# Two more adaLN groups mixed on VectorE, and router logits taken from the raw residual

**Trace summary.** The page is one execution under the profiler, slowest core; times in us unless marked ns, Lnnn a source line. Parts: engine busy times, 40 slices in busy tenths (PEclk is TensorE's granted clock), DMA queues, the critical chain, the costliest instruction groups (busy, mean ns, idle before and its releaser), DMA issues.

```text
span 1319.6 us, 24586 instructions
## 1 busy us (share of the span) xinstructions
PE 1195.2 (91%) x10260; PEld 704.6 (53%) x10260; DVE 483.8 (37%) x1279; ACT 322.7 (24%) x719; POOL 123.1 (9%) x188
## 2 busy tenths in 40 slices
PE   4788998889999899899979999999999997699987
PEld 2346544447885454654547743555564445475544
DVE  1355211358003522721128865431641115651113
ACT  1240111340123621211125311320311114411113
POOL 2000110220000000111120000000012120011111
PEclk9898999899999999899989999999899997899998
DMA  9999999899426882298979863432789987469983
GB/s 352 401 421 421 405 410 421 302 388 312 178 80 247 291 334 100 88 409 348 404 273 402 329 264 128 133 123 96 303 350 369 413 325 309 193 252 356 385 357 136
DMA packets 89708, 389.56 MB, mean 295 GB/s; under 512 B 10456, under 2 KB 38604, under 8 KB 53240
## 3 DMA queue, kind: packets, MB, share of 16 engines
q1 hardware_dynamic: 71568, 336.61, 65.3%
q0 software_dynamic: 17456, 51.07, 10.6%
q10 hardware_dynamic: 568, 0.23, 0.1%
HBM read 370.96 MB, written 27.96 MB: 302 GB/s over the span
## 4 chain that ended last, share of the span: by engine, by line
PE 75%; DMA 11%; DVE 5%; issue 2%; SPq 2%; ACT 2%; POOL 1%; POOLq 0%; DVEq 0%; ACTq 0%
PE bank L520 69%; DMA sb_ring<-in_w_ada 3%; PE bank L1016 3%; SPq L478 2%; DMA slot_out<-sb_arena,sb_homes 2%; DMA sb_ring<-in_w_exp_down 2%; DMA sb_arena<-token_rows,sb_rows 2%; DMA sb_arena<-slot_out,sb_slots 2%; POOL sb_arena L2230 1%; PE bank L1034 1%; PE bank L1067 1%; DMA slot_out<-sb_arena 1%; DVE sb_xT L2092 1%; PE bank L942 1%; ACT sb_hT L1277 0%
## 5 line engine op out<-in xcount | busy, mean ns | idle before, releaser
L520 PE MATMUL bank<-sb_ring,sb_arena 128*32 128x256 f32 (+1 forms) x6112 | 449.6, 428 | 20.2 <-DMA sb_ring<-in_w_exp_down 10.6
L520 PEld LDWEIGHTS bank<-sb_ring,sb_arena 128*32 128x32 f32 x6112 | 212.8, 111 | 199.5 <-issue 109.8
L520 PE MATMUL bank<-sb_arena 128*128 128x128 f32 (+11 forms) x776 | 142.0, 363 | 12.2 <-DVE sb_arena L1938 8.0
L520 PE MATMUL bank<-sb_ring,sb_hT 128*128 128x256 f32 x624 | 142.3, 390 | 6.0 <-ACT sb_hT L1277 6.0
L520 PEld LDWEIGHTS bank<-sb_ring,sb_hT 128*128 128x128 f32 x624 | 121.6, 196 | 28.4 <-issue 10.6
L520 PEld LDWEIGHTS bank<-sb_arena 128*128 128x128 f32 (+2 forms) x776 | 104.0, 196 | 46.1 <-issue 12.9
L2039 DVE TENSOR_TENSOR sb_arena<-sb_arena,bank 128x256 f32<-128x256 f32 x40 | 16.8, 421 | 248.5 <-PE bank L520 248.5
L520 PE MATMUL bank<-sb_arena,sb_ring 128*128 128x384 f32 (+2 forms) x288 | 93.9, 501 | 0.9 <-ACT sb_arena L1334 0.9
L520 PE MATMUL bank<-sb_hT,sb_ring 128*128 128x384 f32 x256 | 84.9, 494 | 2.6 <-ACT sb_hT L1277 2.6
L520 PE MATMUL bank<-sb_ring,sb_cond 128*2 128x512 f32 x576 | 71.8, 617 | 7.8 <-DMA sb_ring<-in_w_ada 7.5
L2046 DVE COPY sb_arena<-bank 128x512 f32<-128x512 f32 x40 | 27.7, 691 | 135.6 <-PE bank L520 135.6
(11 more groups left out here) (333 smaller groups left out, 1116.1 us busy)
## 6 DMA issues: line engine op xcount, KB each, us to landing
sb_ring<-in_w_ada SPq DMA_DIRECT2D x96, 1024.0 KB, 10.6
sb_ring<-in_w_exp_gate SPq DMA_DIRECT2D x60, 1024.0 KB, 10.8
sb_ring<-in_w_exp_up SPq DMA_DIRECT2D x60, 1024.0 KB, 12.7
sb_ring<-in_w_exp_down SPq DMA_DIRECT2D x60, 1024.0 KB, 14.6
sb_ring<-in_w_mlstm_in SPq DMA_DIRECT2D x12, 1024.0 KB, 9.5
token_rows<-sb_arena POOLq DMA_DIRECT2D x12, 512.0 KB, 4.5
slot_out<-sb_arena POOLq DMA_DIRECT2D x9, 512.0 KB, 8.8
sb_scratch<-in_w_exp_gate SPq DMA_DIRECT2D x4, 1024.0 KB, 8.0
```

Of the source, the lines that this page charges most:

```text
L520: return pe.matmul(out, lhsT, rhs, start=first, stop=last)
```

**Timings so far.**

| quantity | value |
|---|---|
| time, median of 3 (lowest to highest) | 1317.56 us (1310.33 to 1317.65) |
| profiled execution: its own time / its span | 1321.33 us / 1319.6 us |
| TensorE (PE) matmul busy | 1195.2 us, 91% of the span |
| VectorE (DVE) busy | 483.8 us, 37% |
| ScalarE (ACT) busy | 322.7 us, 24% |
| mean DMA rate | 295 GB/s |
| chain that ended last, by engine | PE 75%, DMA 11%, DVE 5%, issue 2%, ACT 2% |

**Computes.**

```python
for i in range(DEPTH):                       # 4; mixers: pooling, mLSTM, attention, pooling
    mod = ada_mod(c, w_ada[i], b_ada[i])     # silu(c) @ w + b: six vectors of 1024; c_ctx for context
    h = modulate(rmsnorm(x, norm_mix[i]), mod[:, 0], mod[:, 1])      # h * (1 + scale) + shift
    y = mixer(h)
    x = x + mod[:, None, 2] * y
    h = modulate(rmsnorm(x, norm_ffn[i]), mod[:, 3], mod[:, 4])
    x = x + mod[:, None, 5] * moe(h, w_router, b_router, w_exp_gate[i], w_exp_up[i], w_exp_down[i])

def moe(h, w_router, b_router, wg, wu, wd):  # 16 experts in 4 groups, the 2 best of the best group
    scores = sigmoid(h @ w_router)
    ...
```

**Modification.** Group 10 takes the place of group 9 in attention's q projection, group 9 that of group 8 in attention's input projection; group 8 is mixed by VectorE between the residual chunks of layer 1's output projection, group 11 between those of layer 2's. In layers 1 to 3 the router logits are computed from `xT`, before the norm is known, with router weights that were multiplied by the modulation's amplitude (`w_ra`); the scale `rstd` is applied to the finished logits, and the shift's share, `shift @ w_router`, is computed in the mixer and added as a row. The scaling of `hT`, its shift and its transposes are split into two halves, the second behind the choice of experts. The counts of picks take 5 matmuls (9 before). The mix weights `comb` are computed later.

```diff
+TURNS = [0, 2, 4, 1, 3, 5]
...
+        in_values = [[(view(9240, 2048), 0, 2048)], [(view(3072, 2048), 0, 2048)]]
         in_keys = [[(view(5568, 2048), 0, 2048)], [(view(7616, 2048), 0, 2048)]]
         in_latents = [[(hflat[:, 0:2048], 0, 2048)], [(hflat[:, 2048:3072], 0, 1024), (view(0, 1024), 1024, 2048)]]
-        ACC = {4: in_squares, 8: in_keys, 9: in_latents}
+        ACC = {4: in_squares, 8: in_values, 9: in_keys, 10: in_latents, 11: in_keys}
         MIXED = tuple(ACC)
-        BESIDE = {c: (10, (c - 4) // 2) for c in range(4, 20, 2)}
-        COLUMNS_BESIDE = {21: 10}
+        ADA_OUTPUT = [(), (8,), (11,), ()]
...
-        ADA_MIXER = [(), (5, 6, 7), (10,), ()]
-        ADA_WINDOW = [(3,), (), (11,), ()]
+        ADA_MIXER = [(), (5, 6, 7), (), ()]
+        ADA_WINDOW = [(3,), (), (), ()]
...
+                    mixed_units(8, 2 * i, 2 * i + 1)
...
-                    mixed_units(8, *((0, 1), (2, 3, 4), (5, 6, 7))[i])
+                    mixed_units(9, *((0, 1), (2, 3, 4), (5, 6, 7))[i])
                 for i in range(4):
                     add((A["w_mla_qb"][j][:, i * 384:(i + 1) * 384], QL // P, 384), 1536, (qp_full, i + 1))
-                    mixed_units(9, 2 * i, 2 * i + 1)
+                    mixed_units(10, 2 * i, 2 * i + 1)
                 for i in range(2):
                     add((A["w_mla_kvb"][j][:, i * 1024:(i + 1) * 1024], KVL // P, 1024), 2048, (vt_full, 4 * (i + 1)))
-                ada_units(*ADA_MIXER[L])
                 for i in range(4):
+                    mixed_units(11, 2 * i, 2 * i + 1)
...
+            def norm_squares(n, a, b):
+                for k in range(a, b):
                     if k % 2 == 0 or k == KC - 1:
                         pe.wait_ge(sq_ready, 6 * n + (k // 2 + 1 if k < KC - 1 else 5))
                     q = k % 4
                     ins = mm(ps[6][32 * q:32 * q + 32, 0:TOK], mean_ones[:, 0:32], sq[:, k, :], k < 4, k >= 4)
-                ins.then_inc(ms_full, 1)
+                if b == KC:
+                    ins.then_inc(ms_full, 1)
+
+            def norm_mean(n):
                 pe.wait_ge(sq_ready, 6 * n + 6)
                 mm(ps[6][:, 0:TOK], mean_ones[:, 32:32 + P], rstd[:, :], True, True).then_inc(ms_full, 1)
+
+            def norm(n):
+                norm_squares(n, 0, KC)
+                norm_mean(n)
+
+            def raw_logits(L, n, a, b):
+                pe.wait_ge(wra_ready, L)
+                for k in range(a, b):
+                    pe.wait_ge(x_ready, 8 * n + k + 1)
+                    q = k % 4
+                    ins = mm(ps[5][32 * q:32 * q + 32, 0:TOK], w_ra[:, k, :, :].rearrange("p c e -> p (c e)"), xT[:, k, :],
+                             k < 4, k >= 4)
+                    if k >= 4:
+                        ins.then_inc(lg_full, 1)
+
+            def shift_logits(L, bank):
+                pe.wait_ge(mod_added, 3 * L + 2)
+                for c in range(2):
+                    for k in range(KC):
+                        ins = mm(bank[0:1, c * NE:(c + 1) * NE], mod[:, L, 24 + k, c:c + 1], w_rt[:, k, :], k == 0, k == KC - 1)
+                ins.then_inc(sr_full, 1)
+
+            def norm_routed(L, n):
+                for a, b in ((0, 2), (2, 4), (4, 6), (6, 7), (7, 8)):
+                    raw_logits(L, n, a, b)
+                    norm_squares(n, a, b)
+                norm_mean(n)
+                for g in ADA_OUTPUT[L]:
+                    ada_sum(g)
+                pe.wait_ge(sr_ready, L)
+                for t in range(NT):
+                    c = min(t, 1)
+                    mm(ps[4][:, t * NE:(t + 1) * NE], ones[0:1, :], shift_row[:, c * NE:(c + 1) * NE], t == 0, False)
+                pe.wait_ge(lg_ready, L + 1 + (L > 0))
+                for t in range(NT):
+                    c = min(t, 1)
+                    ins = mm(ps[4][:, t * NE:(t + 1) * NE], lg[:, t * P:(t + 1) * P], fold[:, c * NE:(c + 1) * NE], False, t == NT - 1)
+                ins.then_inc(rt_full, 1)
...
             def pool_mixer(r):
+                if r:
+                    shift_logits(3, ps[7])
...
+                shift_logits(1, ps[5])
...
             def mla(r):
+                shift_logits(2, ps[7])
...
-                        ada_columns(9)
-                    ada_beside(c)
...
-                side(ps[6], w_rt, n)
-                for c in range(2 * NT):
-                    if c == 2:
-                        unfold(ps[6], L + 1 + (L > 0), rt_full)
+                def count_picks():
+                    pe.wait_ge(mask_ready, L + 1)
+                    pick = rt[:, 5, :]
+                    sums = ps[6][:, 64:64 + (NT + 1) * NE]
+                    mm(sums[:, NE:], ones[:, :], pick, True, False)
+                    mm(sums[:, 0:NE], tri[:, 0:P], pick[:, 0:NE], False, False)
+                    mm(sums[:, NE:NT * NE], tri[:, 0:P], pick[:, NE:], False, False)
+                    mm(sums[:, 2 * NE:], ones[:, :], pick[:, 0:2 * NE], False, False)
+                    mm(sums[:, NT * NE:], ones[:, :], pick[:, 0:NE], False, True).then_inc(pos_full, 1)
+
+                if L == 0:
+                    side(ps[6], w_rt, n)
+                for c in (range(2 * NT) if L == 0 else TURNS):
+                    if L and c == 1:
+                        count_picks()
+                    if L == 0 and c == 2:
+                        unfold(ps[6], 1, rt_full)
+                    pe.wait_ge(h_ready, 16 * n + (8 if c % 2 == 0 else 16))
+                    if L and c == 4:
+                        pe.wait_ge(rt_e, L + 1)
...
-                pe.wait_ge(mask_ready, L + 1)
-                pick = rt[:, 5, :]
-                for t in range(NT + 1):
-                    for q in range(min(t, NT - 1) + 1):
-                        ins = mm(ps[6][:, 64 + t * NE:64 + (t + 1) * NE], tri[:, 0:P] if q == t else ones[:, :],
-                                 pick[:, q * NE:(q + 1) * NE], q == 0, q == min(t, NT - 1))
-                ins.then_inc(pos_full, 1)
+                if L == 0:
...
+            def shift_chunks(n, bias, a, b):
+                for k in range(a, b):
+                    for c in range(2):
+                        act.wait_ge(h_scaled, 16 * n + 2 * k + c + 1)
+                        o = h_out(k, c)
+                        act.activation(o, o, ACT.Identity, bias=bias[:, k, c:c + 1]).then_inc(h_ready, 1)
...
+                def turned_rows(half):
+                    for i, c in enumerate(TURNS if L else range(2 * NT)):
+                        if i // NT == half:
+                            act.wait_ge(ht_full, 2 * NT * L + i + 1)
+                            act.activation(htok[:, c // 2, :].rearrange("p (k q) -> p k q", k=KC)[:, :, (c % 2) * 64:(c % 2 + 1) * 64],
+                                           ps[c][:, :].rearrange("p (q k) -> p k q", k=KC), ACT.Copy).then_inc(ht_ready, 1)
+
+                bias = mod[:, L, 24:32, :]
+                shift_chunks(n, bias, 0, 2 if L else KC)
                 act.wait_ge(rt_full, L + 1)
-                act.activation(rt[:, 1, :], ps[6][:, 0:48], ACT.Exp, scale=-1.0).then_inc(rt_e, 1)
-                for c in range(2 * NT):
-                    act.wait_ge(ht_full, 2 * NT * L + c + 1)
-                    act.activation(htok[:, c // 2, :].rearrange("p (k q) -> p k q", k=KC)[:, :, (c % 2) * 64:(c % 2 + 1) * 64],
-                                   ps[c][:, :].rearrange("p (q k) -> p k q", k=KC), ACT.Copy).then_inc(ht_ready, 1)
+                act.activation(rt[:, 1, :], ps[4 if L else 6][:, 0:48], ACT.Exp, scale=-1.0).then_inc(rt_e, 1)
+                if L:
+                    shift_chunks(n, bias, 2, 4)
+                turned_rows(0)
+                if L:
+                    shift_chunks(n, bias, 4, KC)
+                turned_rows(1)
...
+            def scale_input(gain, lo, hi):
+                for k in range(lo, hi):
+                    for c in range(2):
+                        a, b = SPAN[c]
+                        v.scalar_tensor_tensor(out=hT[:, k, a:b], in0=xT[:, k, a:b], scalar=gain[:, k, c:c + 1], in1=rstd[:, a:b],
+                                               op0=ALU.mult, op1=ALU.mult).then_inc(h_scaled, 1)
...
+            def residual(r, gate, src, wait, mixed):
+                for g in mixed:
+                    mix(g, 0)
                 for c in range(KC):
+                    if r == 2 and c == KC - 1:
+                        v.wait_ge(out_c, 16 * 9)
                     if wait is not None:
                         v.wait_ge(y_full, wait + c + 1)
                     for q in range(2):
...
                         ins = v.scalar_tensor_tensor(out=xT[:, c, a:b], in0=src(c)[:, a:b], scalar=gate[:, c, q:q + 1],
                                                      in1=xT[:, c, a:b], op0=ALU.mult, op1=ALU.add)
                     ins.then_inc(x_ready, 1)
+                    for g in mixed:
+                        if c + 1 < KC:
+                            mix(g, c + 1)
...
+            def shift_copy(L, bank):
```

(109 more changed lines are left out.)

51 lines of the change are left out of this document (20 added, 31 removed).

**Predicted.** TensorE was taken to bound the kernel where the change acts, except router stages, where it waits for a ScalarE and VectorE chain. 17 + 7 - 3 - 2 = 19 us gave 1298 us, 8 times in 10 between 1284 and 1312.

**After the run.** Run time went down by 1.3%.

The median of three executions fell from 1317.56 us to 1299.75 us (1293.10 to 1300.99); the ratio is 0.987, with a 95% interval from 0.9832 to 0.9908. The profiled execution took 1300.99 us, with a span of 1299.3 us (1319.6 before).

A forecast was written before the change was run, and what follows sets the result against it.

The forecast's parts named there:

- The router chain: Router stages, layers 1 to 3: exponential 1.5 us and gather 14 us after the scale, saving 17 us in all.
- Attention: Layer 2's attention: TensorE sets the pace, so losing group 10's 8.3 us of matmuls saves 7 us.
- The output projections: Layers 1 and 2: mixing puts VectorE 0.3 us behind per chunk, costing 2 us and 1 us.
- the prediction's way to a slower kernel: Output projections: 16 late mixed rows each delay the residual about 2 us, 1331 us; slower by over 1% had 0.05.
- The small costs: Added work for the raw-residual router: the shift's logits, sums and router weights cost perhaps 2 us.

**Why the prediction came out right, and where its terms were off.**

The prediction was 1298 us, from savings of 24 us and costs of 5; the medians are 1299.75 and, with the same kernel run again, 1295.12 us. The main cause is shown: TensorE's work left attention, and the norm scale's chain to the gather became 4.1 to 5.3 us shorter in each of three layers. Of the 20.3 us between the two profiled spans, the three stretches from output (or pooling) projection to the first expert matmul gave 16.5 and attention 7.6; the other stretches took 3.7 back. The 16.5 are 14.7 us of shorter chains and 4.6 us behind the gather, less 2.0 us by which the scale came later and 0.7 us ahead of the last residual.

- **The router chain: right in mechanism, a little too high.** The prediction had the exponential 1.5 us after the scale and the gather 14 us after it, 17 us for three layers. Measured: 2.5 us and 15.0 us in all three, against 20.36, 19.04 and 20.25 before, so 14.7 us. The prediction put the second half of the scaling beside the counts, at no cost; in the trace of layer 1 that half ends the chain, with ScalarE's last copy of its transposes at 541.52, where VectorE's places were ready at 539.90. Scaling hT in one piece ahead of the choice, with the raw logits kept, put the gather back by 2.4, 1.0 and 2.9 us.
- **Behind the gather: not foreseen.** From the gather to the first expert matmul the kernel before took 8.23, 10.53 and 9.64 us in layers 1 to 3, at granted clocks of 0.81, 0.71 and 0.69, and the kernel after 6.76, 8.68 and 8.40 us, at 1.00, 0.77 and 0.79: 4.6 us less. In layers 1 and 3 these are the same 60 matmul records in both; in layer 2 eight of group 11's stood among them before. With the new router alone and all groups left in their places, layers 1 and 3 took 9.11 and 9.42 us here. What raised the clock is not shown.
- **Attention: right.** The prediction took 7 us from 8.3 us of group 10's matmuls. The stretch from first scores to output projection went from 68.05 to 60.47 us; the same instructions took 57.95 to 62.86 us in the other kernels that have them. 32 matmuls of the same form put back, without any weights being loaded, brought it to 67.18; with 64 it was 71.50, and the kernel took 1311.06 us where the kernel after took 1295.12 beside it. That VectorE waited 19.4 us there for score matmuls was the row that told this.
- **The output projections: mis-sized.** The prediction had VectorE fall 0.3 us behind with each chunk, from two operations of 2.35 us: 2 us at the end of layer 1's projection and 1 us in layer 2, although by its own working both layers have the same eight rows. Each operation did last that long (median 2346 ns in the kernel after), but neighbours on VectorE overlap by 0.08 us: the two took 4.61 us together, and the cycle with the residual 5.18 us, against 5.16 us of TensorE's. The last residual ended 42.44 us after the projection's first matmul in layer 1 (42.30 before) and 42.34 in layer 2 (42.22): 0.3 us for both. Nor did late rows hold each residual up by 2 us, the prediction's way to a slower kernel. The Trainium skill, in "VectorE: DVE Perf Modes", section "The perf-mode tier table", gives 2293 ns for an f32 operation on two tensors of 2048 columns and 1227 ns for one on a tensor and a scalar. The trace comes within 4% of both, with 2346 ns for a multiply-add and 1268 ns for the first row's multiplication.
- **The small costs: named in part.** The prediction had 2 us for the shift's logits, sums and router weights. The shift's logits cost 0.9 us, in layer 1 alone, where they stand just ahead of the projection; in layers 2 and 3 they stand in TensorE's wait for `hT`. The router weights, 0.47 us, stand in VectorE's wait for the projection in layer 1. The raw logits themselves were not counted: they stand in TensorE's queue among the sums of squares, and the norm scale came 5.10, 4.66 and 4.78 us after the last residual, where it came 4.17 us after it: 2.0 us in three layers.
- **Also not foreseen: the halves help each other.** With the new router alone the time fell by 8.5 us, with the groups moved alone by 6.2, with both by 17.8 (24.3 when it was run again). Each of these is uncertain by 3 to 6 us, so the times alone do not show it. Layer 2's router stage does: 75.96 us before, 73.15 with the router alone, 77.36 with the groups moved alone, and 70.67 with both. Group 11's matmuls filled waits in the old chain and were free there; in the shorter chain the first of them stood 5.31 us between the fold of the logits and the transposes, and the gather came 17.56 us after the scale instead of 14.99.
- **What took 3.7 us back** lies mostly between layer 1's experts and layer 2's projection (147.22 us before, 150.62 after, 145.75 to 148.80 in the other traces). In both profiled executions of the kernel after, TensorE waited about 2 us there amid the sums of squares for nothing that the profile shows, as its timeline in the second has it:

```profile
688.54 1.53 PE L525 MATMUL bank<-sb_scratch,sb_mean_ones 128*32 128x384 f32 x13
692.03 0.84 PE L525 MATMUL bank<-sb_scratch,sb_mean_ones 128*32 128x384 f32 x3 [1.95 <-issue]
```

All five traces that have both halves of the change show this wait, of 1.62 to 2.16 us; those of the kernel before, of the router alone and of the groups moved alone do not. In the five, TensorE goes on 2.4 to 2.6 us after the start of a 16 KB transfer on a queue that the profile names "instruction"; the other three have such a transfer beside these sums too, without the wait. The cause stayed open; no experiment was made on it.

That the forecast is so near the time is also luck: the chains gave 2.3 us less than forecast, the costs in the output projections were put too high by 2.7 us, and the 4.6 us gained behind the gather, the raw logits' 2.0 us and the wait above were not in it. These partly cancel.

**What to carry to other kernels.**

In this kernel, work that TensorE did inside its wait for other engines was free (3.15 us of it left layer 2's old router chain, which became no shorter), and work in a stretch that TensorE filled cost most of its duration (8.3 us of matmuls lengthened attention by 6.7 us, 16.6 us by 11.5): ask of each stretch which of the two it is before moving work off the engine. When a chain is made shorter, look again at what was parked in its waits, and at which engine's last step now releases the end: here it passed from VectorE to ScalarE. What is added to a queue ahead of the chain's first step can delay the chain: the raw logits among the squares did so by 0.5 to 0.9 us a layer.

**What the runs showed of the hardware.**

The same TensorE instructions took different times in different executions, and the granted clock went with it. Attention without group 10's matmuls took 57.95, 59.97, 60.47 and 62.86 us in four kernels, at granted clocks of 0.96, 0.93, 0.92 and 0.88. The gather and the row numbers, 60 matmul records, took from 6.76 to 9.42 us up to the first expert matmul in the kernels with the new router, wherever no adaLN matmul stood among them: 6.76 us at 1.00 (layer 1 of the kernel after), 8.68 at 0.77 (its layer 2), 9.42 at 0.70 (layer 3 with the router alone).

Work added to TensorE was in part paid back so: 16.6 us of filler matmuls lengthened attention by only 11.5 us, at a granted clock of 1.00 instead of 0.93. Whether work taken off TensorE can make a serial stage longer is not shown. Without group 11's matmuls, and with the old router, the chain from norm scale to gather in layer 2 took 20.26 us instead of 19.04, and the nine sums of the counts 4.0 us instead of 2.8, at a granted clock of 0.81 instead of 0.89; but layer 3's chain, with the same instructions in both kernels, took 19.13 and 20.25 us, and its sums 2.9 and 4.0 us.
